# One half of the queries ahead of keys, values and the halo rows, with the identity made on GpSimd

### What is the reference?

```python
h = rmsnorm(x, g_pre)
proj = jnp.einsum('btd,de->bte', h, w_in)              # (2048, 1024) x (1024, 8448)
xc, bg, cg, zc, q, k, v, za, ga, gb = jnp.split(proj, SPLIT_IDX, axis=-1)
ua = silu(zc) * short_gated_conv(xc, bg, cg, w_conv)   # causal, 3 taps
q, k = rope(q, positions), rope(k, positions)          # 16 and 2 heads of 64
ub = silu(za) * sliding_window_attention(q, k, v, sinks)
merged = sigmoid(ga) * (ua @ w_proj_conv) + sigmoid(gb) * (ub @ w_proj_attn)
return x + rmsnorm(merged @ w_out, g_post)
```

### What was edited?

Weights are stored as before (pair 0 keys and values, pairs 1 and 2 the first half of the queries) but loaded in the order 1, 2, 0, and rows in the order 1, 2, 0, so units 0 to 3 are the first half of the queries, 4 and 5 keys and values, 6 to 9 the second half. The identity is made by GpSimd and not loaded. The gains are loaded from ScalarE's queue. TensorE splits the first two query units into pieces by weight part and row tile. The transposes of the rotated queries, keys and their copies move to other units, with a unit between two query transposes.

```diff
-KV, Q, CONV, ZA, GATES, YAB, Y, UNITS = 0, 2, 10, 42, 50, 66, 82, 90
+KV, CONV, ZA, GATES, YAB, Y, UNITS = 4, 10, 42, 50, 66, 82, 90
+Q = [0, 6]
+KV_LAST = KV + 1
+PAIRS_FIRST = [1, 2, 0]
+TILE_ORDER = [1, 2, 0]
...
@@ sync engine
-            load_x(0)
-            sp.dma_start(gpre_cols[:, :], g_pre).then_inc(gpre_loaded, 16)
-            sp.dma_start(ident[:, :], masks[:, 0:P]).then_inc(ident_loaded, 16)
-            for unit in range(KV, Q):
-                sp.dma_start(w_raw[:, 0, unit, :], weights[0, :, unit * COLS:(unit + 1) * COLS])\
-                    .then_inc(kv_loaded[unit], 16)
-                load_x(unit + 1)
+            for unit in range(2):
+                load_x(TILE_ORDER[unit])
+                sp.dma_start(w_raw[:, 0, unit, :], weights[PAIRS_FIRST[0], :, unit * COLS:(unit + 1) * COLS])\
+                    .then_inc(first_loaded[unit], 16)
             load_pair(1)
+            load_x(TILE_ORDER[2])
+            load_pair(2)
...
             sp.dma_start(sink[:, :], sinks.broadcast_to([P, HEADS])).then_inc(consts_loaded, 16)
-            load_pair(2)
@@ tensor engine
+            def first_slab_high(unit, t):
+
+                hi, lo = parts(unit, 2)
+                pe.wait_ge(w_hi_ready, unit + 1)
+                pe.wait_ge(h_hi_ready, TT * t + 1)
+                for a in range(2):
+                    nc.tensor.matmul(bank(USE_Q[0] + t), h_hi[:, 2 * unit + a, own_cols(t)], hi[:, a, :],
+                                     start=unit == 0 and a == 0, stop=False)
...
+            def kv_tile(n):
+
+                t = TILE_ORDER[n]
+                dst = bank(USE_KV + n)[:, 0:2 * KVH * HD]
+                if n == 0:
+
+                    pe.wait_ge(x_normed, TT * TILES)
+                else:
+                    wait_bank(USE_KV + n)
+                pe.wait_ge(h_ready, TT * (n + 1))
...
             pe.wait_ge(zeros_set, 1)
-            warm_up(7)
+            warm_up(6)
             spread_gain()
-            warm_up(3)
-            for half in range(2):
-                transpose_h(0, half)
-            for t in range(TILES):
-                kv_tile(t, 0)
-                if t + 1 < TILES:
+            warm_up(4)
+            transpose_h(0, 0)
+            warm_up(1)
+            first_slab_high(0, 0)
+            first_slab_low_weights(0, 0)
+            first_slab_low_rows(0, 0)
+            transpose_h(0, 1)
+            first_slab_high(1, 0)
+            first_slab_low_rows(1, 0)
+            transpose_h(1, 0)
+            first_slab_low_weights(1, 0)
+            for unit in range(2):
+                first_slab_high(unit, 1)
+                first_slab_low_weights(unit, 1)
+            for unit in range(2):
+                first_slab_low_rows(unit, 1)
+            transpose_h(1, 1)
+            for s in range(2, SLABS):
+                for t in range(TT):
+                    pe.wait_ge(h_ready, TT * (t + 1))
+                    wait_weights(s)
+                    ins = slab(s, s, t, bank(USE_Q[0] + t), h_hi, h_lo, own_cols(t))
+                ins.then_inc(unit_done, 1)
+            for n in range(TILES):
+                kv_tile(n)
+                if n == 0:
                     for half in range(2):
-                        transpose_h(t + 1, half)
-                kv_tile(t, 1)
-            for unit in range(Q, CONV):
-                half, s = divmod(unit - Q, SLABS)
-                slab_unit(unit, s, USE_Q + TT * half, h_hi, h_lo, own_cols)
-                if unit == Q + 2:
+                        transpose_h(2, half)
+            for s in range(SLABS):
+                slab_unit(Q[1] + s, s, USE_Q[1], h_hi, h_lo, own_cols)
+                if s in (1, 3):
+                    transpose_q(s // 2)
+                if s == 2:
                     transpose_k()
-                if unit >= CONV - TT:
-                    transpose_q(unit - CONV + TT)
...
-                if unit in (CONV + 2, CONV + 3):
-                    transpose_q(TT + unit - CONV - 2)
+                if unit in (CONV + 2, CONV + 4):
+                    transpose_q(TT + (unit - CONV - 2) // 2)
@@ scalar engine
-            input_squares(0)
+            act.dma_start(gpre_cols[:, :], g_pre).then_inc(gpre_loaded, 16)
+            input_squares(TILE_ORDER[0])
             weights_hi(0)
-            input_squares(1)
             input_hi(0, 0)
+            input_squares(TILE_ORDER[1])
+            weights_hi(1)
             input_hi(0, 1)
-            weights_hi(1)
-            input_squares(2)
             input_hi(1, 0)
+            weights_hi(2)
             input_hi(1, 1)
-            weights_hi(2)
-            input_hi(2, 0)
-            input_hi(2, 1)
-            for unit in range(3, BUFS):
+            weights_hi(3)
+            input_squares(TILE_ORDER[2])
+            for unit in (KV, KV_LAST):
                 weights_hi(unit)
...
@@ vector engine
-            for t in range(TILES):
-                input_norm(t)
-                for half in range(2):
-                    input_lo(t, half)
-                weights_lo(t)
+            input_norm(0, 0)
+            weights_lo(0)
+            input_lo(0, 0)
+            input_norm(0, 1)
+            input_norm(1, 0)
+            weights_lo(1)
+            input_lo(0, 1)
+            input_lo(1, 0)
+            input_norm(1, 1)
+            weights_lo(2)
+            input_lo(1, 1)
+            for unit in range(3, Q[1]):
+                weights_lo(unit)
+            for half in range(2):
+                input_norm(2, half)
+            for half in range(2):
+                input_lo(2, half)
...
@@ gpsimd
+            nc.gpsimd.memset(ident[:, :], 1.0).then_inc(ones_set, 1)
+            pool.wait_ge(ones_set, 1)
+            nc.gpsimd.affine_select(ident[:, :], ident[:, :], pattern=[[-1, P]], compare_op=ALU.is_equal, fill=0.0,
+                                    base=0, channel_multiplier=1).then_inc(ident_set, 1)
```

More of the change, by code:

```diff
@@ L54 @@
 RING = 4
-USE_KV, USE_Q = 0, TILES
-USE_CONV = USE_Q + 2 * TT
+USE_KV = TT
+USE_Q = [0, USE_KV + TILES]
+USE_CONV = USE_Q[1] + TT
 USE_ZA = USE_CONV + 4 * KT
@@ L158, in build, with rows_ps @@
                                for t in range(TT)]]
-        def rows_ps(t):
-            first = 2 * (t % 2)
+        def rows_ps(n):
+            first = 2 * (n % 2)
             return side_ps[:, first:first + 2, :].rearrange("p k n -> p (k n)").rearrange("p (c n) -> p c n", n=P)
@@ L178, in build @@
         gpre_loaded = sem("gpre_loaded")
-        ident_loaded = sem("ident_loaded")
+        ones_set = sem("ones_set")
+        ident_set = sem("ident_set")
         consts_loaded = sem("consts_loaded")
         gpost_loaded = sem("gpost_loaded")
-        kv_loaded = [sem(f"kv_loaded{i}") for i in range(KV, Q)]
+        first_loaded = [sem(f"first_loaded{i}") for i in range(2)]
         w_loaded = [sem(f"w_loaded{i}") for i in range(RAW_PAIRS)]
@@ L260, in load_pair @@
             def load_pair(pair):
-                sp.dma_start(w_raw[:, pair % RAW_PAIRS, :, :], weights[pair].rearrange("p (a n) -> p a n", a=2))\
+                stored = PAIRS_FIRST[pair] if pair < len(PAIRS_FIRST) else pair
+                sp.dma_start(w_raw[:, pair % RAW_PAIRS, :, :], weights[stored].rearrange("p (a n) -> p a n", a=2))\
                     .then_inc(w_loaded[pair % RAW_PAIRS], 16)
@@ L352, in warm_up @@
                 for _ in range(count):
-                    nc.tensor.matmul(bank(USE_KV), zeros[:, 0, 0:P], zeros.rearrange("p a n -> p (a n)"),
+                    nc.tensor.matmul(bank(USE_Q[0] + 1), zeros[:, 0, 0:P], zeros.rearrange("p a n -> p (a n)"),
                                      start=True, stop=True)
             def spread_gain():
-                pe.wait_ge(ident_loaded, 16)
+                pe.wait_ge(ident_set, 1)
                 pe.wait_ge(gpre_widened, 1)
@@ L362, in spread_gain, with transpose_h @@
                 ins.then_inc(gpre_ready, 1)
[L364 to L368, removed]
+            def transpose_h(n, half):
+                t = TILE_ORDER[n]
+                pe.wait_ge(x_normed, TT * n + half + 1)
+                if n >= 2:
+                    pe.wait_ge(h_ready, TT * (n - 2) + half + 1)
                 for c in range(half * SLABS, (half + 1) * SLABS):
-                    ins = nc.tensor.transpose(rows_ps(t)[:, c, :], x_normed_rows[:, t, c * P:(c + 1) * P], ident[:, :])
+                    ins = nc.tensor.transpose(rows_ps(n)[:, c, :], x_normed_rows[:, t, c * P:(c + 1) * P], ident[:, :])
@@ L371, in transpose_h @@
                 ins.then_inc(h_transposed, 1)
[L373 to L380, removed]
-                    for a in range(SLABS):
[L382 to L394, removed]
+            def first_slab_high(unit, t):
[5 more added lines that the diff above has]
+                                     start=unit == 0 and a == 0, stop=False)
@@ new lines, in first_slab_low_weights, with first_slab_low_rows @@
+            def first_slab_low_weights(unit, t):
```

(165 more changed lines are left out.)

### What did one profiled run look like?

One profiled execution on the slowest core, in us unless ns is written; L12 is line 12 of the kernel. 1 busy time (PEld: TensorE's weight loads), 2 busy tenths in 40 slices (PEclk: granted clock), 3 DMA queues, 4 the chain that ended last, 5 costly groups with the idle time before them and its releaser, 6 DMA issues.

```text
span 306.7 us, 4358 instructions; the slowest of 8 cores (303.8 to 306.7 us)
## 1 busy us (share of the span) xinstructions
PE 291.7 (95%) x1653; PEld 255.5 (83%) x1653; DVE 229.5 (75%) x391; ACT 171.8 (56%) x291; POOL 4.4 (1%) x18
## 2 busy tenths in 40 slices
PE   5589999989999999999999999999999999999992
PEld 4479887979999998999998888888888888888881
DVE  1377969899989898898989999996544557556615
ACT  3445454546696577768686867695455334533420
POOL 1000000000000000000000000000000000000001
PEclk9969999999999999999999999999999999999998
DMA  6973665651744454444344463448946556464003
GB/s 148 281 273 141 201 213 166 205 180 33 240 141 157 170 167 173 155 142 137 137 139 138 143 240 131 173 142 266 268 153 223 182 190 222 137 191 153 0 0 138
DMA packets 8660, 51.29 MB, mean 167 GB/s; under 512 B 1344, under 2 KB 1600, under 8 KB 3008
## 3 DMA queue, kind: packets, MB, share of 16 engines
q1 hardware_dynamic: 8640, 51.02, 51.1%
HBM read 49.96 MB, written 1.05 MB: 166 GB/s over the span
## 4 chain that ended last, share of the span: by engine, by line
PE 83%; DVE 8%; DMA 3%; ACT 2%; issue 2%; SPq 1%; DVEq 0%; POOLq 0%; POOL 0%; ACTq 0%
PE ring_ps L338 31%; PE ring_ps L329 20%; PE ring_ps L315 13%; PE side_ps L338 7%; DMA x_rows<-x 3%; DVE w_lo L746 3%; PE side_ps L446 2%; PE side_ps L432 2%; PE side_ps L421 2%; DVE att L743 1%; PE ring_ps L389 1%; PE ring_ps L383 1%; DVE qu L746 1%; PE side_ps L370 1%; DVE h_both L746 1%
## 5 line engine op out<-in xcount | busy, mean ns | idle before, releaser
L746 DVE TENSOR_TENSOR w_lo<-w_raw,w_hi 128x1024 fp32r<-128x1024 f32 x90 | 109.3, 1220 | 27.9 <-ACT w_hi L546 27.4
L546 ACT ACTIVATE w_hi<-w_raw 128x1024 fp32r<-128x1024 f32 x90 | 93.8, 1055 | 64.4 <-PE ring_ps L338 39.8
L329 PE MATMUL ring_ps<-h_both,w_hi 128*128 128x512 f32 x192 | 69.3, 398 | 0.0
L338 PE MATMUL ring_ps<-w_hi,h_both 128*128 128x512 f32 x192 | 60.0, 390 | 0.0
L329 PE MATMUL ring_ps<-h_both,w_lo 128*128 128x256 f32 x192 | 49.8, 280 | 0.0
L315 PE MATMUL ring_ps<-h_both,w_hi 128*128 128x258 f32 x256 | 46.1, 282 | 0.0
L338 PEld LDWEIGHTS ring_ps<-w_hi,h_both 128*128 128x128 f32 x192 | 36.0, 188 | 7.5
L329 PEld LDWEIGHTS ring_ps<-h_both,w_hi 128*128 128x128 f32 x192 | 35.8, 188 | 6.5
L315 PEld LDWEIGHTS ring_ps<-h_both,w_hi 128*128 128x128 f32 x256 | 39.4, 188 | 0.3
L338 PE MATMUL ring_ps<-w_lo,h_both 128*128 128x512 f32 x96 | 37.4, 389 | 0.0
L329 PEld LDWEIGHTS ring_ps<-h_both,w_lo 128*128 128x128 f32 x192 | 36.3, 189 | 1.3
(11 more groups left out here) (110 smaller groups left out, 383.2 us busy)
## 6 DMA issues: line engine op xcount, KB each, us to landing
w_raw<-weights SPq DMA_DIRECT2D x44, 1024.0 KB, 6.0
w_raw<-weights SPq DMA_DIRECT2D x2, 512.0 KB, 9.7
x_rows<-x SPq DMA_DIRECT2D x2, 512.0 KB, 10.8
out<-zc SPq DMA_DIRECT2D x4, 256.0 KB, 2.3
zc<-x SPq DMA_DIRECT2D x1, 512.0 KB, 3.3
prob<-g_post SPq DMA_DIRECT2D x1, 512.0 KB, 8.0
mask<-masks SPq DMA_DIRECT2D x1, 384.0 KB, 11.8
rope<-tables SPq DMA_DIRECT2D x1, 192.0 KB, 12.1
```

The lines of the kernel that those rows point to most:

```text
L329: ins = nc.tensor.matmul(dst, w, moving, start=kt == 0 and n == 0, stop=kt == KT - 1 and n == 1)
L338: ins = nc.tensor.matmul(dst, left[:, kt, cols], w[:, a, :], start=kt == 0 and n == 0, stop=kt == KT - 1 and n == 2)
L546: return nc.scalar.activation(dst, src, ACT.Copy)
L746: return nc.vector.tensor_tensor(dst, a, b, ALU.subtract)
```

### What were the times without the change?

| | |
|---|---|
| median of 3 runs | 308.91 us |
| the profiled execution: its time, its span | 308.5 us, 306.7 us (slowest core 5) |
| spans of the eight cores | 303.8 to 306.7 us |
| TensorE busy | 291.7 us, 95% |
| VectorE busy | 229.5 us, 75% |
| ScalarE busy | 171.8 us, 56% |
| HBM read | 49.96 MB, 166 GB/s with the writes |
| the chain that ended last: TensorE, VectorE, DMA | 83%, 8%, 3% |

### Faster or slower?

Change in run time: +0.68%.

The changed kernel takes 310.47 us (median of 5 runs, 309.68 to 310.72) against 308.31 us (5 runs): a ratio of 1.0068, with a 95% interval of 1.0054 to 1.0082. It is slower by 2.2 us. Where an execution was disturbed (325 to 343 us, with a lower clock on cores of one die), it is left out of the times here. The profiled execution took 310.72 us; its spans are 305.1 to 309.0 us over the eight cores, against 303.8 to 306.7 us before.

The account below looks back on a forecast made before the run. TensorE, 97% busy from 60 us on, was taken as the bound, the first 30 us as set by arriving rows and weights; 3 us gained before the convolution and part of 1.3 us gave 305.7 from 308.9 us, range 303.4 to 308.4.

Parts of the forecast that it names:

- Spreading the transposes drops the 1.3 us that they waited for VectorE.: Second half's query transposes on TensorE: spread apart, they lose their 1.3 us wait for VectorE, counted in part.
- Work that TensorE starts earlier at the start should carry to the end.: Whole kernel: TensorE is 97% busy from 60 us on, so work it starts earlier should carry to the end.
- the first product: Start of the kernel: first weights usable at perhaps 9.5 to 10.5 us, TensorE's first product near 12.
- keys and values near 26: Start: keys and values wait for their weight units and the normed halo rows, to about 26 us.
- the 3 us to be gained at the start of the convolution: After four query units near 48 us, transposes of keys and queries end near 50, against 53.1 before: 3 us gained.
- the 11 of the sum: Key and value products, 10.1 us at full clock, with 1.0 of transposes: from about 26 to near 37 us.
- The transposes at 52.52 us: Kernel before: taken as the first transposes of the second half's queries, beginning at 52.52 us.
- The identity needs no transfer, so spreading the gain can start near 5 us.: Start of the kernel: without an identity transfer, spreading the gain can start near 5 us, not 6.70.
- The way to slower that was named: TensorE idles about 8 to 12 us, low clock makes four query units 10.8 us longer; end near 312; slower 0.08.

### Why was the prediction wrong?

The forecast was 305.7 us (range 303.4 to 308.4), faster with a chance of 0.74. The kernel went from 308.31 to 310.47 us. Two steps failed: that spreading the query transposes could only remove a wait, and that work which TensorE starts earlier carries to the end.

**The main cause.** The second half's two query transposes were moved apart by one unit, and the copies on ScalarE and VectorE with them. That put the last ScalarE copy behind the exponentials of the first attention step, which take 2.2 us. VectorE, which turns the same copy into its low part and is busy 94% of the time from 50 to 72 us already before, waits 1.28 us for the copy. From the first attention step's row maxima (their negation) to the low part of its probabilities VectorE needs, on the slowest core (its other cores agree within 0.03 us),

| kernel | us |
|---|---|
| before | 16.79 |
| the change | 18.03 |
| before, with the query transposes spread | 18.03 |
| the change, transposes put back | 16.80 |
| the change, the copy alone put ahead of the exponentials | 16.78 |

TensorE then waits 1.9 us for that low part before the third step's scores, and on four of eight cores its clock is halved for 3.4 us right after, which costs 1.7. With only that one ScalarE copy put ahead of the exponentials, the changed kernel took 307.47 us in place of 310.47; with the second half's query transposes and copies back at consecutive units 307.29; and the spread alone, in the kernel before, took 310.65 against 308.15.

**"Spreading the transposes drops the 1.3 us that they waited for VectorE."** This step failed. It did drop those 1.3 us: no wait for the query copies is left in TensorE's waits. But alone it cost the kernel 2.5 us. The wait was looked at from TensorE alone: the spread was never followed through ScalarE's queue, where the moved copy changes places with a step's exponentials. The Trainium skill, page "TensorE: Matmul & The Clock Gate", section "Architectural detail: the array is 16× 32×32, not 1× 128×128", says that ScalarE and VectorE take their instructions strictly first in, first out. The trace agrees: the copy's transposes were done by 68.6 us and ScalarE was idle from 66.5 to 70.7, but the copy ran at 72.89, right behind the exponentials.

**"Work that TensorE starts earlier at the start should carry to the end."** This failed too. The start itself was sized within 1 to 2 us: the first product was put near 12 us and came at 12.98, keys and values near 26 and came at 28.05, and the 3 us to be gained at the start of the convolution were 2.1 (50.80 against 52.91). Part of this is luck: keys and values came 2 us late, and then took 10.0 us with their transposes and not the 11 of the sum. (The transposes at 52.52 us, from which the gain was counted, are the last of the first half's queries and not the second half's; the point is the same.) But VectorE's rotation of the second half's queries was only 0.52 us ahead (56.58 against 57.10), and TensorE waited for it, 0.8 to 1.3 us by core. Averaged over the eight cores TensorE was 1.6 us ahead and VectorE 0.4.

Two things stood in the way. One was tested. The new order left VectorE idle for 4.29 us near 30 us, waiting for halo rows whose transposes stand behind the first key and value tile. With these transposes ahead of that tile the changed kernel took 308.14 us, 2.3 less, and both engines reached the convolution 2 us earlier. With this and the second half's query transposes put back, it took 305.86 us. That this is close to the forecast is chance, since the forecast was for a kernel with neither repair. The other was not tested. The copies of the keys' transposes, at 38 to 43 us in the kernel before, stand in the changed kernel around the start of the convolution. The low part of the keys' copies in the kernel before:

```profile
40.87 2.26 DVE L746 TENSOR_TENSOR kk<-side_ps,kk 64x384 fp32r<-64x384 f32 x4 [2.38 <-ACT kk L546]
```

and in the changed kernel

```profile
50.35 2.26 DVE L801 TENSOR_TENSOR kk<-side_ps,kk 64x384 fp32r<-64x384 f32 x4 [1.29 <-ACT kk L597]
```

From there VectorE works without a gap up to the rotation, which starts 4.2 us behind the convolution's first product on every core of the kernel before and 5.3 to 5.8 us behind in the changed kernel; with the halo's transposes put first it is still 5.3. So the traces point to the place of the key copies, and not to the idle time near 30 us, for the lead of 1.1 us or more that VectorE lost against TensorE; this is not shown, as no run put them back. The whole start, without the spread, is worth 0.9 us (307.29 against 308.15).

**"The identity needs no transfer, so spreading the gain can start near 5 us."** It started at 7.70, later than before (6.70): the gains' transfer, moved to ScalarE's queue, landed so that VectorE waited 5.4 us for it, against 2.9. That another transfer would become the last to arrive was not looked at. No run separates its cost, and the first weights and the first product came earlier all the same.

**The way to slower that was named** (TensorE idle from 8 to 12 us, then half clock through all four query units) did not come. The first four query units ran at full clock on the slowest core and on five others; one had 6.8 us at half clock, from 8.2 us on, and one 3.4 us. The clock did take a part, but at 90 us. Its cost is 1 less the mean clock, times the span. Averaged over cores and runs that is 3.8 us before, 2.6 with the change, and 1.3 with the copy put ahead of the exponentials. The time is set by the slowest of eight cores, and on the slowest core of each run it is 4.3 us with the change and 2.0 with the copy ahead. So about 2.3 of the 2.8 us between these two kernels' slowest spans (308.54 and 305.76) are clock, and the shorter wait (1.2 for 1.9 us) is 0.7.

### What carries over to other kernels?

Before an operation is moved by one slot, look at what it now stands behind in every queue it has a part in, not only in the engine whose wait it is to remove: here 1.3 us saved on TensorE cost VectorE, which had no slack there, 1.28 us, and the kernel 2.5. Work started earlier on the busiest engine is a gain only as far as the engine that sets the pace later is also earlier; compare one instruction of that engine, here VectorE's rotation of the queries, 0.5 us ahead where TensorE was 2.1. In an otherwise gapless stretch a short wait can cost nearly its own length again in clock, here 1.7 us behind 1.9, and the time is that of the slowest core, which is likely to be one that pays it.

### What did the runs show of the hardware?

An idle time of 1.9 us on TensorE, with 0.2 to 0.3 us a few microseconds ahead of it, was followed by a stretch of 3.4 us at half clock on 4 of 8 cores in the changed kernel, on 4 of 8 with the halo rows' transposes put first, and on 1 of 8 in the kernel before with the query transposes spread. With the ScalarE copy put ahead of the exponentials the idle time was 1.2 us (and 0.8 to 1.5 for the rotation, 30 us earlier), and none of 8 fell to half clock behind either; nor did any with the query transposes put back, where it was 1.1 us for the transposes and 0.9 to 1.2 for the rotation. Each is one execution of eight cores. What decides which core falls is not shown.

The Trainium skill, page "TensorE: Matmul & The Clock Gate", section "Part 1: The HAM clock gate (the "warmup" mystery)", has a table of two levels, 1.2 GHz for an idle array and 2.4 GHz for a busy one. The seven profiled executions agree on the two levels: on each of the eight cores every stretch was granted 1.0 or 0.5 of full, and means between them, such as 0.57 from 90 to 94 us on one core, are stretches with both. In that stretch the low level was granted while TensorE was busy again, behind an idle time of 1.9 us.
